# Half tiles of the output projection cut into steps of three matmuls and spread through the recurrence

## The chip, the cores and the metric

The kernel runs on one core of one Trainium2 chip. The time is the device time of one execution in microseconds. Before the change it was 2997.3 us, the median of 3 runs (2995.74 to 2998.14).

## What is computed

One layer of a hybrid decoder for 320 tokens (256 of a prompt, and 8 new tokens of each of 8 running sequences), width 2048, float32. It is a feed-forward block, a mixer, and a second feed-forward block. The mixer makes one input projection, runs sparse attention on one half of its width (8 tiles of 128 rows) and a gated linear recurrence with 8 heads on the other half, and merges both by one output projection:

```
a = rms_norm(o_att, attn_gain)
h = rms_norm(o_hg, hg_gain) * silu(og)
y = concatenate([a, h]) @ w_out
```

The recurrence goes over the prompt in 4 chunks of 64 tokens and hands a state of 128x128 per head from chunk to chunk. For the sample tokens each head updates 8 states, one per sequence.

## The kernel before, in words

Tokens lie along the free dimension (320 columns), features along the 128 partitions. A float32 weight is split into a rounded part (`hi`) and a rest (`lo`), and a product is three matmuls of the type fp32r: hi by hi, hi by lo, lo by hi. All of the work of this change lies between the attention and the second feed-forward block.

**The output projection** has 32 half tiles (`N_OUT`). Half tile i makes output tile i % 16 from input tiles 0 to 7 (the attention's, i below 16) or 8 to 15 (the recurrence's). Its weights are 128x1024: SyncE loads them into one of four `oraw` buffers (`out_load`), ScalarE writes `ohi` (`act_out`, line 1693), VectorE writes `olo` (`dve_out`, line 1697), TensorE runs 8 steps of three matmuls of 320 columns into `bank[i % 2]` (`pe_out`, lines 1716 to 1718), and VectorE adds the bank to `xt` (`dve_out_evict`, line 1705). `ohi`, `olo` and the bank are double buffered, so half tile i waits for the eviction of i-2 (`o_ev`) and for its own `olo` (`o_lo`).

**The recurrence** is laid out in 20 beats, and every engine walks through them in the same order by hand:
- even beats 0 to 8 are `pe_hgrn_scores(c)`: four parts of scores (line 1731; 16 columns each for the prompt's chunks, one part of 64 columns for the sample), then 8 transposes (line 1738). VectorE makes their inputs in `dve_decays` and `dve_decayed` (lines 1799 to 1822) and masks their results in `dve_masked` (line 1834), ScalarE makes the exponentials and copies the transposed keys to `kst` (line 1785).
- odd beats 1 to 7 are `pe_hgrn_results(c)`: for 8 heads a matmul with the masked scores (line 1751) and, from chunk 1 on, one with the state (line 1753), then 8 matmuls for the state's update (line 1758). VectorE copies the results and updates the state (`dve_results`, lines 1845 to 1855).
- beats 10 to 17 are `pe_head(h)` for the sample tokens: one matmul with the masked scores (line 1874), 8 of 8 columns with the states (line 1876), two of 512 columns for the update (line 1885). From beat 12 on comes `pe_head_sum` (line 1923, 320 columns, sum of squares of head b-12). Behind that sum follow the root on ScalarE (line 1929), reciprocal, scale and gate on VectorE (`dve_head_scale`, lines 1934 to 1939), and the split into `xh` (line 1680) and `xl` (GpSimd, line 1684), which half tiles 16 and above read.

TensorE's instructions are one queue in this order, with float32 matmuls of the recurrence recorded as two instructions each. The table `OUT_AT` says behind which beat a whole half tile is issued: half tiles 0 to 10 behind beats 0 to 10, 11 to 15 behind beats 12, 14, 17, 18 and 19. Half tiles 16 to 31 follow behind the last beat.

Of the kernel before, what the change touches and what calls it, by code (L numbers as in the profile page):

```python
# [22 lines left out]
KT = D // P  # L23
# [12 lines left out]
HG = 8  # L36
# [13 lines left out]
N_OUT = 2 * KT  # L50
# [36 lines left out]
def build(nc, io, scr):  # L87
    ctx = ExitStack()
    with ctx:
# [10 lines left out]
        s = Sems(lambda n: ctx.enter_context(nc.semaphore(n)))  # L100
# [968 lines left out]
            sp.dma_start(io["o_hgrn_sample"][0, :, h].rearrange("b d e -> d b e"), s0[h % SLOTS][:, :, :]  # L1069
                         ).then_inc(s[f"sn_out{h % SLOTS}"], 16)  # L1070

        OUT_AT = {**{b: b for b in range(11)}, 12: 11, 14: 12, 17: 13, 18: 14, 19: 15}
        BEAT_OF = {i: b for b, i in OUT_AT.items()}
        BEATS = 20

        def out_buffer(i):
            return (i + 2) % 4
# [8 lines left out]
        def mix_sync(sp):  # L1086

            for i in range(2):
                out_load(sp, i)
            sp.wait_ge(s["s_o"], 4 * NB + 1)  # L1090
            sp.dma_start(xt[:, :, :], scr["x"]).then_inc(s["xt_ld"], 16)
            for i in range(2, 4):
                out_load(sp, i)
            sp.wait_ge(s["tile_done"], IN0 + N_IN + 2)
            for h in range(SLOTS):
                state_in(sp, h)
            for b in range(BEATS):
                if b == 9:
                    sp.wait_ge(s["h_st"], 4)
                    sp.dma_start(io["o_hgrn_prompt"][0, 0].rearrange("h d e -> d h e"), st[:, :, :]).then_inc(s["y_out"], 16)  # L1100
                if b >= 11 and b - 11 < HG:
                    state_out(sp, b - 11)
                if b >= 12 and SLOTS <= b - 12 + SLOTS < HG:
                    state_in(sp, b - 12 + SLOTS)
                if b in OUT_AT and OUT_AT[b] + 5 < N_OUT:
                    i = OUT_AT[b]
                    if i == 0:
                        out_load(sp, 4)
                    out_load(sp, i + 5)
            for i in range(21, N_OUT):  # L1110
                out_load(sp, i)
            for k in range(SLOTS):
                sp.wait_ge(s[f"sn_out{k}"], 16 * (HG // SLOTS))
# [590 lines left out]
                dve.wait_ge(s["xt_ld"], 16)  # L1704
            dve.tensor_tensor(xt[:, m, :], xt[:, m, :], bank[i % 2][:, 0:T], ALU.add).then_inc(s["o_ev"], 1)

        def pe_out(pe, i):
            pe.wait_ge(s["o_lo"], i + 1)
            if i >= 2:
                pe.wait_ge(s["o_ev"], i - 1)  # L1710
            for k in range(8):
                x = 8 * (i // KT) + k
                if i % KT == 0:
                    pe.wait_ge(s["x_lo"], x + 1)
                c = slice(k * P, (k + 1) * P)
                pe.matmul(bank[i % 2][:, 0:T], ohi[:, i % 2, c], xh[:, x, :], start=k == 0, stop=False)  # L1716
                pe.matmul(bank[i % 2][:, 0:T], ohi[:, i % 2, c], xl[:, x, :], start=False, stop=False)  # L1717
                mm = pe.matmul(bank[i % 2][:, 0:T], olo[:, i % 2, c], xh[:, x, :], start=False, stop=k == 7)  # L1718
            mm.then_inc(s["o_done"], 1)


        def pe_hgrn_scores(pe, c):
            a = bank[2]
            if c:
                pe.wait_ge(s["h_am"], 4 * c)
            for k in range(parts(c)):
                pe.wait_ge(s["h_mul2"], 4 * c + k + 1)
                d, q = keys_of(c, k), part(c, k)
                nk = d.shape[2]
                for h in range(HG):  # L1730
                    mm = pe.matmul(a[0:nk, h * 64 + q.start:h * 64 + q.stop], d[:, h, :], dq_[:, c % 2, h, q],
                                   start=True, stop=True)
                mm.then_inc(s["h_a"], 1)
            pe.wait_ge(s["h_ks"], c + 1)
            if c:
                pe.wait_ge(s["h_kst"], 2 * c)
            for h in range(HG):
                tr = pe.transpose(bank[3 + h // 4][0:64, (h % 4) * P:(h % 4 + 1) * P], ks_[:, c % 2, h, :], ident[:, :])
            tr.then_inc(s["h_kt"], 1)

        def pe_hgrn_results(pe, c):
            half = 64 * (c % 2)
            r, i = slice(half, half + 64), c // 2
            pe.wait_ge(s["h_am"], 4 * c + 4)
            pe.wait_ge(s["h_kst"], 2 * c + 2)
            if c:
                pe.wait_ge(s["h_o"], c)
                pe.wait_ge(s["h_st"], c)
            for h in range(HG):
                o = bank[5][:, h * 64:(h + 1) * 64]  # L1750
                mm = pe.matmul(o, vt[r, i, h * P:(h + 1) * P], am[r, h, :], start=True, stop=c == 0)
                if c:
                    mm = pe.matmul(o, st[:, h, :], qi_[:, c % 2, h, :], start=False, stop=True)
            mm.then_inc(s["h_op"], 1)
            if c == 0:
                pe.wait_ge(s["o_rt"], 1)
            for h in range(HG):
                mm = pe.matmul(bank[6 + h // 4][:, (h % 4) * P:(h % 4 + 1) * P], kst[r, h * P:(h + 1) * P],
                               vt[r, i, h * P:(h + 1) * P], start=True, stop=True)
            mm.then_inc(s["h_ds"], 1)  # L1760

        def act_decays(act, c):
            for k in range(parts(c)):
# [101 lines left out]
        def pe_head(pe, h):  # L1865
            wait_state(pe, h)
            if h == 0:
                pe.wait_ge(s["h_o"], 4)
                pe.wait_ge(s["h_am"], 17)
                pe.wait_ge(s["h_kst"], 10)  # L1870
            if h >= 2:
                pe.wait_ge(s["h_oe"], h - 1)
            o = head_bank(h)
            pe.matmul(o, vt[0:64, 2, h * P:(h + 1) * P], am[0:64, h, :], start=True, stop=False, skip_group_check=True)
            for b in range(NB):
                mm = pe.matmul(o[:, TS * b:TS * b + TS], s0[h % SLOTS][:, b, :], qi_[:, 0, h, TS * b:TS * b + TS],  # L1876
                               start=False, stop=b == NB - 1, skip_group_check=True)
            mm.then_inc(s["h_so"], 1)
            pe.wait_ge(s["h_vm"], h + 1)
            if h:  # L1880
                pe.wait_ge(s["h_sn"], 2 * h)
            else:
                pe.wait_ge(s["h_st"], 4)
            for k in range(2):
                mm = pe.matmul(bank[6 + k][:, :], kst[0:64, h * P:(h + 1) * P],  # L1885
                               vm_[:, h % 2, 4 * k:4 * k + 4, :].rearrange("p b e -> p (b e)"), start=True, stop=True)
            mm.then_inc(s["h_sd"], 1)

        def dve_head(dve, link, h):
            slot = s0[h % SLOTS]  # L1890
# [51 lines left out]
        def mix_pe(pe):  # L1942
            pe_in(pe)
            pe.wait_ge(s["ev"], EV_IN)
            pe.wait_ge(s["s_o"], 4 * NB + 1)
            pe_values_turned(pe)
            pe_att_sums(pe)
            pe.wait_ge(s["hv_eva"], 3)
            pe.wait_ge(s["hv_evd"], 3)
            for b in range(BEATS):  # L1950
                if b < 2 * (NC + 1):
                    if b % 2 == 0:
                        pe_hgrn_scores(pe, b // 2)
                    elif b // 2 < NC:
                        pe_hgrn_results(pe, b // 2)
                elif b - 10 < HG:
                    pe_head(pe, b - 10)
                if b >= 12:
                    pe_head_sum(pe, b - 12)
                if b in OUT_AT:  # L1960
                    pe_out(pe, OUT_AT[b])
            for i in range(KT, N_OUT):
                pe_out(pe, i)

        def mix_act(act):
# [9 lines left out]
            for x in range(8):  # L1975
                act_mixed_hi(act, x)
            for b in range(BEATS + 1):
                if b in OUT_AT:
                    act_out(act, OUT_AT[b] + 1)
                if b < 2 * (NC + 1):  # L1980
                    if b % 2 == 0:
                        if b // 2 < NC:
# [24 lines left out]
        def mix_dve(dve):  # L2007
# [8 lines left out]
            dve_att_scale(dve)  # L2016
            dve_decayed(dve, link, 0)
            for b in range(BEATS):
                if b < 2 * NC:
                    if b % 2 == 0:  # L2020
                        dve_decays(dve, b // 2 + 1)
                    else:
                        dve_decayed(dve, link, b // 2 + 1)
                if b in OUT_AT:
                    i = OUT_AT[b]
                    if i:
                        dve_out_evict(dve, i - 1)
                    dve_out(dve, i + 1)
                if b < 2 * (NC + 1):
                    if b % 2 == 0:  # L2030
                        dve_masked(dve, b // 2)
                    elif b // 2 < NC:
                        dve_results(dve, link, b // 2)
                if 0 <= b - 10 < HG:
                    dve_head(dve, link, b - 10)
                if 0 <= b - 12 < HG:
                    dve_head_scale(dve, link, b - 12)
# [257 lines left out]
```

## Time and profile before

| what | value |
|---|---|
| median of 3 runs | 2997.3 us |
| the profiled execution's own time | 2994.87 us |
| its span, first to last instruction | 2993.1 us |
| TensorE busy | 2918.4 us (98%) |
| VectorE busy | 1478.4 us (49%) |
| ScalarE busy | 969.5 us (32%) |
| mean granted TensorE clock | 0.973 |

A busy TensorE is not a TensorE at its full rate: a matmul counts as busy at half clock too, and it is then busy for twice as long. The granted clock is 1.00 at 2.4 GHz and 0.50 at 1.2 GHz. Rows of the timeline give the start from the span's start in us, the duration in us, the engine, the line, the operation with the tiles it writes and reads, its shape and how many were merged into the row.

### The profile page before, as it was taken

The page shows a single profiled execution, that of the slowest core. Times are in us where ns is not written, and L with a number is a line of the kernel's source. Part 1 is how long each engine was busy: PE and PEld are TensorE (multiplying, and loading weights), DVE is VectorE, ACT ScalarE, POOL GpSimd, SP SyncE. Part 2 cuts the span into 40 slices and gives each one's busy share as a digit, 9 for nine tenths or more (in the row PEclk, how much of TensorE's full clock was granted, in tenths as well). Part 3 has the DMA queues.
Part 4 walks back from the last instruction along what each step waited for, and adds up shares of the span by engine and source line. Part 5 has one row for each costly group of instructions (what it writes and reads, how often), then busy time and mean ns, then how long its engine had stood idle before and what let it go on. Part 6 is the DMA issues. An engine that isn't in the chain of part 4 may idle for free.

```text
span 2993.1 us, 46760 instructions
## 1 busy us (share of the span) xinstructions
PE 2918.4 (98%) x18952; PEld 2761.7 (92%) x18952; DVE 1478.4 (49%) x1828; ACT 969.5 (32%) x1097; POOL 130.5 (4%) x193
## 2 busy tenths in 40 slices
PE   8999999999999999999999978999999999999999
PEld 5778999999999999997878868789999999999999
DVE  3424444434444444456666657575544434444433
ACT  3423233223323233333332243234333222332222
POOL 2110000000000010110000001121000000000000
PEclk9999999999999999999999987789999999999999
DMA  8364555455554454553236641335554455455454
GB/s 214 98 195 127 148 147 164 126 147 168 154 148 146 125 165 154 186 162 103 100 126 215 202 155 43 101 118 162 154 153 141 125 148 173 144 154 147 122 147 140
DMA packets 637320, 437.45 MB, mean 146 GB/s; under 512 B 20109, under 2 KB 621901, under 8 KB 629661
## 3 DMA queue, kind: packets, MB, share of 16 engines
q1 hardware_dynamic: 634210, 419.13, 46.7%
q0 software_dynamic: 2608, 13.71, 1.5%
q10 hardware_dynamic: 380, 2.93, 0.3%
q8 instruction: 83, 1.36, 0.2%
q14 instruction: 39, 0.32, 0.0%
HBM read 422.33 MB, written 21.65 MB: 148 GB/s over the span
## 4 chain that ended last, share of the span: by engine, by line
PE 95%; DVE 3%; ACT 1%; issue 1%; DMA 0%; ACTq 0%; DVEq 0%
PE bank L410 21%; PE bank L411 21%; PE bank L412 21%; PE bank L746 4%; PE bank L748 4%; PE bank L747 4%; PE bank L671 2%; PE bank L673 2%; PE bank L672 2%; PE bank L1356 2%; PE bank L1716 1%; PE bank L1717 1%; PE bank L1718 1%; PE bank L1185 1%; PE bank L1885 1%; PE bank L1876 1%
## 5 line engine op out<-in xcount | busy, mean ns | idle before, releaser
L410 PE MATMUL bank<-xh,whi 128*128 128x320 f32 x2816 | 871.4, 309 | 1.1 <-DVE wlo L324 1.1
L411 PE MATMUL bank<-xl,whi 128*128 128x320 f32 x2816 | 871.2, 309 | 0.0
L412 PE MATMUL bank<-xh,wlo 128*128 128x320 f32 x2816 | 871.2, 309 | 0.0
L324 DVE TENSOR_TENSOR wlo<-wraw,whi 128x2048 fp32r<-128x2048 f32 (+1 forms) x305 | 612.5, 2008 | 487.5 <-ACT whi L320 486.3
L320 ACT ACTIVATE whi<-wraw 128x2048 fp32r<-128x2048 f32 (+1 forms) x305 | 513.2, 1683 | 718.5 <-PE bank L412 718.5
L410 PEld LDWEIGHTS bank<-xh,whi 128*128 128x128 f32 x2816 | 529.5, 188 | 2.0 <-issue 1.9
L411 PEld LDWEIGHTS bank<-xl,whi 128*128 128x128 f32 x2816 | 529.4, 188 | 0.0
L412 PEld LDWEIGHTS bank<-xh,wlo 128*128 128x128 f32 x2816 | 529.4, 188 | 0.0
L410 PE MATMUL bank<-hh,whi 128*128 128x320 f32 x1408 | 436.9, 310 | 9.2 <-DVE hl L378 9.2
L411 PE MATMUL bank<-hl,whi 128*128 128x320 f32 x1408 | 436.4, 310 | 0.0
L412 PE MATMUL bank<-hh,wlo 128*128 128x320 f32 x1408 | 436.4, 310 | 0.0
L410 PEld LDWEIGHTS bank<-hh,whi 128*128 128x128 f32 x1408 | 265.5, 189 | 10.2 <-DVE hl L378 10.2
L746 PE MATMUL bank<-xh,whi 128*128 128x320 f32 (+1 forms) x848 | 272.1, 321 | 2.4 <-DVE wlo L731 1.3
L411 PEld LDWEIGHTS bank<-hl,whi 128*128 128x128 f32 x1408 | 265.5, 189 | 0.0
L412 PEld LDWEIGHTS bank<-hh,wlo 128*128 128x128 f32 x1408 | 265.5, 189 | 0.0
L747 PE MATMUL bank<-xl,whi 128*128 128x320 f32 (+1 forms) x848 | 263.5, 311 | 0.0
L748 PE MATMUL bank<-xh,wlo 128*128 128x320 f32 (+1 forms) x848 | 263.4, 311 | 0.0
L340 ACT ACTIVATE sg<-tg 128x320 f32<-128x320 f32 x88 | 41.5, 472 | 449.7 <-DVE tg L362 449.6
L746 PEld LDWEIGHTS bank<-xh,whi 128*128 128x128 f32 (+1 forms) x848 | 159.7, 188 | 27.1 <-issue 24.1
L726 ACT ACTIVATE whi<-wraw 128x2048 fp32r<-128x2048 f32 x52 | 99.4, 1912 | 251.4 <-PE bank L748 245.0
L362 DVE TENSOR_TENSOR tg<-bank,rs 128x320 f32<-128x320 f32 x88 | 43.3, 492 | 242.2 <-PE bank L412 242.2
L747 PEld LDWEIGHTS bank<-xl,whi 128*128 128x128 f32 (+1 forms) x848 | 159.9, 189 | 0.7
(338 smaller groups left out, 3041.7 us busy)
## 6 DMA issues: line engine op xcount, KB each, us to landing
wraw<-in_w_ffn_gate_up SPq DMA_DIRECT2D x176, 1024.0 KB, 5.4
wraw<-in_w_ffn_down SPq DMA_DIRECT2D x128, 704.0 KB, 4.5
wraw<-in_w_mix SPq DMA_DIRECT2D x52, 1024.0 KB, 4.9
pages<-in_cache_cmp SPq DMA_DIRECT2D x128, 128.0 KB, 2.1
oraw<-in_w_mix_out SPq DMA_DIRECT2D x32, 512.0 KB, 3.4
k_sel<-in_slc_k SPq DMA_DIRECT2D x64, 128.0 KB, 2.0
s_v<-in_slc_v SPq DMA_DIRECT2D x64, 128.0 KB
o_win_sample<-in_state_win_kv POOLq DMA_DIRECT2D x8, 1008.0 KB, 16.3
```

Source lines behind the costliest of these rows:

```text
L320: act.activation(whi[:, a % 2, 0:size], wraw[:, a % RAW, 0:size], ACT.Copy).then_inc(s["hi_ready"], 1)
L324: dve.tensor_tensor(wlo[:, a % 2, 0:size], wraw[:, a % RAW, 0:size], whi[:, a % 2, 0:size].bitcast(F32), ALU.subtract).then_inc(s["lo_read ...
L410: pe.matmul(b, whi[:, a % 2, c], h[:, kk, :], start=first, stop=False)
L411: pe.matmul(b, whi[:, a % 2, c], lo_[:, kk, :], start=False, stop=False)
L412: mm = pe.matmul(b, wlo[:, a % 2, c], h[:, kk, :], start=False, stop=end)
L671: pe.matmul(bank[b0 + et][:, :], w1h[:, j, r, e], hi, start=(j, r) == (0, 0), stop=False)
L672: pe.matmul(bank[b0 + et][:, :], w1h[:, j, r, e], lo, start=False, stop=False)
L673: mm = pe.matmul(bank[b0 + et][:, :], w1l[:, j, r, e], hi, start=False, stop=(j, r) == (7, 1))
L726: act.activation(whi[:, g % 2, 0:size], wraw[:, a % 2, 0:size], ACT.Copy).then_inc(s["hi_ready"], 1)
L746: pe.matmul(o, whi[:, g % 2, c], xh[:, k, :], start=k == 0, stop=False)
L747: pe.matmul(o, whi[:, g % 2, c], xl[:, k, :], start=False, stop=False)
L748: mm = pe.matmul(o, wlo[:, g % 2, c], xh[:, k, :], start=False, stop=k == KT - 1)
```

## The change

`OUT_AT` goes. The 16 half tiles that read the attention's part become 128 steps of three matmuls, and `STEPS_AT` says how many of them belong to each beat. `pe_out_steps(pe, b, part, nparts)` issues a share of a beat's steps; it is called at three or four places inside a beat: after each part of the scores but the first and after the transposes, in the middle and at the end of both matmul groups of the results, and in a head after line 1876, between and after the two matmuls of line 1885, and after the sum. Splitting, loading and evicting of a half tile follow in the beat after the one in which TensorE ends the half tile two before it (`split_at`) or the half tile itself (`evict_at`); on VectorE they now stand ahead of `dve_decays` and `dve_decayed`.

```diff
@@ -1069,9 +1069,16 @@
             sp.dma_start(io["o_hgrn_sample"][0, :, h].rearrange("b d e -> d b e"), s0[h % SLOTS][:, :, :]
                          ).then_inc(s[f"sn_out{h % SLOTS}"], 16)
 
-        OUT_AT = {**{b: b for b in range(11)}, 12: 11, 14: 12, 17: 13, 18: 14, 19: 15}
-        BEAT_OF = {i: b for b, i in OUT_AT.items()}
         BEATS = 20
+        STEPS_AT = [6, 7] * 5 + [7] * 8 + [4, 3]
+        assert sum(STEPS_AT) == 8 * KT
+        done_before = [sum(STEPS_AT[:b]) // 8 for b in range(BEATS + 1)]
+
+        def split_at(b):
+            return range(done_before[b - 1] + 2 if b else 1, done_before[b] + 2)
+
+        def evict_at(b):
+            return range(done_before[b - 1] if b else 0, done_before[b])
 
         def out_buffer(i):
             return (i + 2) % 4
@@ -1102,12 +1109,11 @@
                     state_out(sp, b - 11)
                 if b >= 12 and SLOTS <= b - 12 + SLOTS < HG:
                     state_in(sp, b - 12 + SLOTS)
-                if b in OUT_AT and OUT_AT[b] + 5 < N_OUT:
-                    i = OUT_AT[b]
-                    if i == 0:
-                        out_load(sp, 4)
-                    out_load(sp, i + 5)
-            for i in range(21, N_OUT):
+                if b == 0:
+                    out_load(sp, 4)
+                for i in split_at(b):
+                    out_load(sp, i + 4)
+            for i in range(done_before[BEATS - 1] + 6, N_OUT):
                 out_load(sp, i)
             for k in range(SLOTS):
                 sp.wait_ge(s[f"sn_out{k}"], 16 * (HG // SLOTS))
@@ -1704,11 +1710,12 @@
                 dve.wait_ge(s["xt_ld"], 16)
             dve.tensor_tensor(xt[:, m, :], xt[:, m, :], bank[i % 2][:, 0:T], ALU.add).then_inc(s["o_ev"], 1)
 
-        def pe_out(pe, i):
-            pe.wait_ge(s["o_lo"], i + 1)
-            if i >= 2:
-                pe.wait_ge(s["o_ev"], i - 1)
-            for k in range(8):
+        def pe_out(pe, i, k0=0, k1=8):
+            if k0 == 0:
+                pe.wait_ge(s["o_lo"], i + 1)
+                if i >= 2:
+                    pe.wait_ge(s["o_ev"], i - 1)
+            for k in range(k0, k1):
                 x = 8 * (i // KT) + k
                 if i % KT == 0:
                     pe.wait_ge(s["x_lo"], x + 1)
@@ -1716,11 +1723,20 @@
                 pe.matmul(bank[i % 2][:, 0:T], ohi[:, i % 2, c], xh[:, x, :], start=k == 0, stop=False)
                 pe.matmul(bank[i % 2][:, 0:T], ohi[:, i % 2, c], xl[:, x, :], start=False, stop=False)
                 mm = pe.matmul(bank[i % 2][:, 0:T], olo[:, i % 2, c], xh[:, x, :], start=False, stop=k == 7)
-            mm.then_inc(s["o_done"], 1)
+            if k1 == 8:
+                mm.then_inc(s["o_done"], 1)
+
+        def pe_out_steps(pe, b, part, nparts):
+            n0 = sum(STEPS_AT[:b]) + STEPS_AT[b] * part // nparts
+            n1 = sum(STEPS_AT[:b]) + STEPS_AT[b] * (part + 1) // nparts
+            while n0 < n1:
+                n = min(n1, 8 * (n0 // 8) + 8)
+                pe_out(pe, n0 // 8, n0 % 8, n - 8 * (n0 // 8))
+                n0 = n
 
 
         def pe_hgrn_scores(pe, c):
-            a = bank[2]
+            a, b = bank[2], 2 * c
             if c:
                 pe.wait_ge(s["h_am"], 4 * c)
             for k in range(parts(c)):
@@ -1731,15 +1747,20 @@
                     mm = pe.matmul(a[0:nk, h * 64 + q.start:h * 64 + q.stop], d[:, h, :], dq_[:, c % 2, h, q],
                                    start=True, stop=True)
                 mm.then_inc(s["h_a"], 1)
+                if k:
+                    pe_out_steps(pe, b, k - 1, 4)
+            if c == NC:
+                pe_out_steps(pe, b, 0, 2)
             pe.wait_ge(s["h_ks"], c + 1)
             if c:
                 pe.wait_ge(s["h_kst"], 2 * c)
             for h in range(HG):
                 tr = pe.transpose(bank[3 + h // 4][0:64, (h % 4) * P:(h % 4 + 1) * P], ks_[:, c % 2, h, :], ident[:, :])
             tr.then_inc(s["h_kt"], 1)
+            pe_out_steps(pe, b, *((3, 4) if c < NC else (1, 2)))
 
         def pe_hgrn_results(pe, c):
-            half = 64 * (c % 2)
+            half, b = 64 * (c % 2), 2 * c + 1
             r, i = slice(half, half + 64), c // 2
             pe.wait_ge(s["h_am"], 4 * c + 4)
             pe.wait_ge(s["h_kst"], 2 * c + 2)
@@ -1751,13 +1772,19 @@
                 mm = pe.matmul(o, vt[r, i, h * P:(h + 1) * P], am[r, h, :], start=True, stop=c == 0)
                 if c:
                     mm = pe.matmul(o, st[:, h, :], qi_[:, c % 2, h, :], start=False, stop=True)
+                if h == 3:
+                    pe_out_steps(pe, b, 0, 4)
             mm.then_inc(s["h_op"], 1)
+            pe_out_steps(pe, b, 1, 4)
             if c == 0:
                 pe.wait_ge(s["o_rt"], 1)
             for h in range(HG):
                 mm = pe.matmul(bank[6 + h // 4][:, (h % 4) * P:(h % 4 + 1) * P], kst[r, h * P:(h + 1) * P],
                                vt[r, i, h * P:(h + 1) * P], start=True, stop=True)
+                if h == 3:
+                    pe_out_steps(pe, b, 2, 4)
             mm.then_inc(s["h_ds"], 1)
+            pe_out_steps(pe, b, 3, 4)
 
         def act_decays(act, c):
             for k in range(parts(c)):
@@ -1876,6 +1903,7 @@
                 mm = pe.matmul(o[:, TS * b:TS * b + TS], s0[h % SLOTS][:, b, :], qi_[:, 0, h, TS * b:TS * b + TS],
                                start=False, stop=b == NB - 1, skip_group_check=True)
             mm.then_inc(s["h_so"], 1)
+            pe_out_steps(pe, 10 + h, 0, 4)
             pe.wait_ge(s["h_vm"], h + 1)
             if h:
                 pe.wait_ge(s["h_sn"], 2 * h)
@@ -1884,7 +1912,10 @@
             for k in range(2):
                 mm = pe.matmul(bank[6 + k][:, :], kst[0:64, h * P:(h + 1) * P],
                                vm_[:, h % 2, 4 * k:4 * k + 4, :].rearrange("p b e -> p (b e)"), start=True, stop=True)
+                if k == 0:
+                    pe_out_steps(pe, 10 + h, 1, 4)
             mm.then_inc(s["h_sd"], 1)
+            pe_out_steps(pe, 10 + h, 2, 4)
 
         def dve_head(dve, link, h):
             slot = s0[h % SLOTS]
@@ -1953,12 +1984,14 @@
                         pe_hgrn_scores(pe, b // 2)
                     elif b // 2 < NC:
                         pe_hgrn_results(pe, b // 2)
+                    else:
+                        pe_out_steps(pe, b, 0, 1)
                 elif b - 10 < HG:
                     pe_head(pe, b - 10)
                 if b >= 12:
                     pe_head_sum(pe, b - 12)
-                if b in OUT_AT:
-                    pe_out(pe, OUT_AT[b])
+                if b >= 10:
+                    pe_out_steps(pe, b, *((3, 4) if b - 10 < HG else (0, 1)))
             for i in range(KT, N_OUT):
                 pe_out(pe, i)
 
@@ -1975,8 +2008,8 @@
             for x in range(8):
                 act_mixed_hi(act, x)
             for b in range(BEATS + 1):
-                if b in OUT_AT:
-                    act_out(act, OUT_AT[b] + 1)
+                for i in split_at(b) if b < BEATS else ():
+                    act_out(act, i)
                 if b < 2 * (NC + 1):
                     if b % 2 == 0:
                         if b // 2 < NC:
@@ -2016,16 +2049,15 @@
             dve_att_scale(dve)
             dve_decayed(dve, link, 0)
             for b in range(BEATS):
+                for i in split_at(b):
+                    dve_out(dve, i)
+                for i in evict_at(b):
+                    dve_out_evict(dve, i)
                 if b < 2 * NC:
                     if b % 2 == 0:
                         dve_decays(dve, b // 2 + 1)
                     else:
                         dve_decayed(dve, link, b // 2 + 1)
-                if b in OUT_AT:
-                    i = OUT_AT[b]
-                    if i:
-                        dve_out_evict(dve, i - 1)
-                    dve_out(dve, i + 1)
                 if b < 2 * (NC + 1):
                     if b % 2 == 0:
                         dve_masked(dve, b // 2)
```

## Rows read from the trace of the kernel before

**Rows 1.** The page: busy time by engine, and the granted clock in 40 slices.

```profile
PE 2918.4 (98%) x18952; PEld 2761.7 (92%) x18952; DVE 1478.4 (49%) x1828; ACT 969.5 (32%) x1097; POOL 130.5 (4%) x193
...
PEclk9999999999999999999999987789999999999999
```

**Rows 2.** Waits of PE from 1800 to 1992 us: releaser, us, times, longest.

```profile
PE bank L1731 <- DVE dk L1818: 11.6, 3, 9.5
PE bank L1716 <- POOL xl L1684: 0.6, 1, 0.6
```

**Rows 3.** Stretches on PE: length, busy (x instructions), granted clock, DMA share, GB/s.

```profile
1812.96:1833.44 20.48, 20.48 (x188) 1.00 0.25 78
1833.44:1847.10 13.66, 13.66 (x52) 0.50 0.11 40
...
1860.75:1867.58 6.83, 6.83 (x29) 0.50 0.16 62
...
1881.23:1891.47 10.24, 10.24 (x41) 0.50 0.14 51
...
1956.32:1976.80 20.48, 20.48 (x57) 0.50 0.28 87
...
1802.20:1812.96 10.76, 8.46 (x79) 0.50 0.01 2
1812.96:1976.80 163.84, 163.84 (x917) 0.74 0.27 85
```

**Rows 4.** Timeline of PE, recurrence on the prompt.

```profile
1802.20 0.59 PE L1731 MATMUL bank<-dq,dk 128*16 128x16 f32 x16 [9.48 <-DVE dk L1818]
...
1819.32 0.41 PE L1716 MATMUL bank<-xh,ohi 128*128 128x320 f32 x1
1819.57 0.30 PE L1717 MATMUL bank<-xl,ohi 128*128 128x320 f32 x1
...
1822.79 0.31 PE L1718 MATMUL bank<-xh,olo 128*128 128x320 f32 x1
1823.03 2.83 PE L1731 MATMUL bank<-dq,dk 128*16 128x16 f32 x64
1825.79 1.06 PE L1738 MATMUL bank<-ident,ks 128*64 128x128 f32 x8
...
1830.31 0.43 PE L1751 MATMUL bank<-am,vt 64*128 64x64 f32 x2
1830.67 0.44 PE L1753 MATMUL bank<-qi,st 128*128 128x64 f32 x2
...
1837.96 3.78 PE L1758 MATMUL bank<-vt,kst 64*128 64x128 f32 x16
1841.67 0.63 PE L1716 MATMUL bank<-xh,ohi 128*128 128x320 f32 x1
1842.10 0.47 PE L1717 MATMUL bank<-xl,ohi 128*128 128x320 f32 x1
```

**Rows 5.** Timeline of PE, heads of the sample tokens.

```profile
1913.52 1.95 PE L1876 MATMUL bank<-qi,s 128*128 128x8 f32 x16
...
1957.34 3.58 PE L1876 MATMUL bank<-qi,s 128*128 128x8 f32 x16
1960.85 3.78 PE L1885 MATMUL bank<-vm,kst 64*128 64x512 f32 x4
...
1973.76 1.44 PE L1923 MATMUL bank<-osq_h,ones 128*128 128x320 f32 x2
```

**Rows 6.** Timeline of DVE.

```profile
1975.79 2.15 DVE L1934 RECIPROCAL ors_h<-ort_h 128x320 f32<-128x320 f32 x1 [0.57 <-ACT ort_h L1929]
...
1980.68 1.23 DVE L1697 TENSOR_TENSOR olo<-oraw,ohi 128x1024 fp32r<-128x1024 f32 x1 [0.67 <-ACT ohi L1693]
...
1989.29 0.49 DVE L1939 TENSOR_TENSOR proj<-proj 128x320 f32<-128x320 f32 x1
```

**Rows 7.** Timeline of POOL.

```profile
1990.37 0.87 POOL L1684 TENSOR_TENSOR xl<-proj,xh 128x320 fp32r<-128x320 f32 x1 [3.02 <-ACT xh L1680]
```

## The prediction

> **What bounds the kernel now.** I read the page first. TensorE is busy for 98% of the span, so only three things can move the time: its work, its clock, and idle time of TensorE itself. The reader sees in the slices that the granted clock is 9 tenths or more nearly everywhere and sinks to 7 and 8 in slices 24 to 27 [rows 1]. That is the place that the change touches: the beats of the recurrence lie between 1802 and 1991 us.
>
> Second I asked who TensorE waits for there. Only the first scores wait, 11.6 us for VectorE; 9.5 of that is ahead of the first part and the rest lies between the parts of beat 0 [rows 2, 4]. After that it is never out of work: 163.84 us of busy time in 163.84 us. But the mean granted clock of that stretch is 0.74 [rows 3]. With levels of 1.00 and 0.50 alone, that makes 163.84 x 0.26 x 2 = 85 us at the half level, 1.2 GHz. At 2.4 GHz that work would take half as long, so the low clock costs 42.6 us. This is the prize. VectorE, ScalarE and the loads are not what sets this stretch.
>
> Third I asked for the stretches one by one. The clock held from 1812.96 to 1833.44, fell to 0.50 until 1847.10, and fell again at 1860.75, at 1881.23 and, over several heads, from 1956.32 to 1976.80. In each of them TensorE is busy all the time [rows 3]. So it isn't idleness that costs the clock here, but kinds of work. In the timeline, the clock fell 3.1 us into the sweep of lines 1751 and 1753 that starts at 1830.31, and came back 5.4 us after the wide matmuls (320 columns) began at 1841.67 [rows 3, 4]. I call a matmul of 320 columns wide and everything else of the recurrence narrow.
>
> **The change, part by part.** The amount of arithmetic stays. 128 steps are issued before as after; 13 of them move from behind the heads (half tiles 14 and 15, and part of 13) into earlier beats. What changes is the company in which each step runs.
>
> *Price of pieces.* At full clock 24 wide matmuls take 3.5 us (1819.32 to 1822.79), 0.15 each, so a step takes 0.44; at half clock 0.8. The scores of a chunk take 2.83 and the transposes about 0.8 to 1.06. A sweep takes 0.36 for two records, 5.8 for its 32; line 1758 takes 3.78 at half clock [rows 4] and, as I take it, half of that at full. A head's line 1876 takes 1.95 at full and 3.58 at half, line 1885 takes 3.78 and the sum 1.44 at half [rows 5]; I take half of that at full clock.
>
> *Clock in the beats of the prompt.* Before, one sweep is followed by the update and then by 24 wide matmuls without a break, and within those the clock comes back. After, a sweep has one step of 0.44 us in its middle. I take it that this doesn't save the clock, and that it falls 4.4 us into the sweep, about midway between the 3.1 us of the first one and its end at 5.8. Then, at half clock: 2 us of the sweep's full-rate work become 3.5, the six steps left in the beat take 4.8, line 1758 takes 3.8. In that 12 us no more than two steps (1.6 us) stand together; the rest is narrow. I expect no return there. In the even beat behind, the scores with their steps come first and then the transposes with two more steps. The nearest row is beat 0: at half clock, scores, transposes and the first wide matmuls ended with the clock back at 1812.96 [rows 3]. So I put the return about 4.5 us into the even beat. This makes 16 us at half clock for each of chunks 1 and 2, 12 for chunk 3 (a single dense part of scores follows it), and 8 for chunk 0, whose sweep is half as long and may or may not lose the clock: 52 us, where before it was 31 (13.66, 6.83 and 10.24, [rows 3]).
>
> *Clock in the heads.* At half clock a head is 0.7 (line 1874, taken as twice the 0.36 of two records) + 3.58 + 3.78 + 1.44 and 7 steps of 0.8, 15 us; at full it is 7.9. The lone head-with-sum beats from 1956.32 to 1976.80 never got the clock back until the wide matmuls after them [rows 3]. After the change two steps, the sum and two steps stand together, 4.6 us of 320 columns at half clock. I expect the return there in most heads, and the next fall right in the next head's line 1876 and what follows, because over 2 us of line 1876 with 8 columns follow, the kind of work that ran at 0.50 from 1956.32 on. Of a head some 3.5 us then run at full clock and the other 4.4 of 7.9 at half, which is 8.2 us. One head in ten missing its return adds 1.3: 9.5 us x 8 = 76, where before it was 54 (85 less 31).
>
> *Sum of the clock.* 52 + 76 + 4 (below) - 85 = 47 us more at half clock, at half their length 23 us. The scores aren't slowed by the half clock: 16 records took 0.59 us there, while at full clock 64 take 2.83 [rows 4]. About 6 us of the 47 are such, so I take 3 off: **+20 us**. Bounds: the clock comes back as early as before (0), or every second head misses its return (+25 more).
>
> *More changes between kinds.* The first wide matmul after a narrow one takes 0.25 us to the next start instead of 0.15, and from the last wide to the first narrow it is 0.24 [rows 4]: 0.18 per run of wide matmuls, at half clock more (0.43 for the first). Counting the places of the calls, there are about 67 runs after against 15 before: 52 x 0.2 = **+10 us**. Bounds: 4, if the switch hides under a load of weights, and 15 at half-clock prices.
>
> *Idle time.* In beat 0 three steps fill gaps between the parts of the scores: -1. Results of a chunk now stand two steps behind the transposes, not eight, while VectorE has to mask and ScalarE to copy `kst`: at half clock covered, at full clock up to 1 us a chunk: +1 in all. At the end: before, from the end of head 7's update at 1973.76 the chain of three rounds of reciprocal, scale and gate, with a split and an eviction between them, ends at 1991.24 with the last `xl` [rows 5, 6, 7]. 17.5 us, filled by 31 steps and the sums. After, only 18 steps and three sums stand there, 10.5 us at full and 12.5 us with a part at half clock, and the chain, one split and one eviction (1.23 + about 0.5) shorter, still takes 16. TensorE waits 3.5 us ahead of the last steps of half tile 16; before, the gaps there were 0.6. That is **+3** with the first two. The clock falls in such a wait (the 4 us above). What hides this today is half tiles 13 to 15, and that cover is gone.
>
> *Loads.* The 512 KB loads of `oraw` keep their number and their release (`olo` of the buffer's last user), behind the same loads and stores of states in SyncE's queue, and TensorE had no wait for them [rows 2]. 0. Splits on ScalarE and VectorE keep their number; they stand ahead of `dve_decays` instead of behind it, with about a beat to spare. 0.
>
> *Sum.* 20 + 10 + 3 = 33. The profiled execution took 2994.9 us, of which 2993.1 are its span and 1.8 lie around it and stay. 2994.9 + 33 = 3028; the median of the runs lies 2.4 us above the profiled one, so **3030 us**.
>
> **The rivals.**
> *Even mixing holds the clock (10%).* Averaged over a pair of beats, wide work is a third of the time, and from 1812.96 to 1833.44 a mix with 0.7 us more wide work per beat held 1.00 [rows 3]. If it holds everywhere, 42.6 us come back, less 10 for the runs and 5.6 for the tail, which is longer at full clock: 2997.3 - 27 = 2970. It decides if the sweeps, with one step in them, keep the clock; against it speak the three stretches at 0.50 that begin in sweeps [rows 3].
> *The clock is low about as long as before (20%).* Falls and returns shift but sum to 85 us. Then runs and tail are left: +13, 3010. The Trainium skill, page "TensorE: Matmul & The Clock Gate", section "Why this matters for your kernels", names idle gaps between bursts as what costs the clock; by that rule a reordering without idle would change nothing of it, which is this case. The trace disagrees that idleness is needed: 0.50 at 13.66 us busy of 13.66 [rows 3].
> *A partial gain (5%).* The heads, where steps are densest, hold the clock (-76 + 10), the prompt's beats don't: 52 + 10 + 4 - 85 = -19 at half clock, -10, and +13 for the rest: 3000.
> *Likeliest (65%)*: 3030, own range 3014 to 3055.
>
> **How the numbers follow.** The range takes the second rival in and leaves out the first and the edge of the third: 3004 to 3055. 0.2% is 6 us and is about what a measurement of this kernel can tell from no change. Faster by more: the first rival and the edge of the third, 0.12. Within: the rest of the third and a little of the second, 0.06. Slower: 0.82, the likeliest case and nearly all of the second rival.
>
> **What would show each step.** In the profile after: granted clock of the stretch of the beats (about 0.65 to 0.70, not 0.74 or more) and the time from the first transposes to the end of half tile 16 (some 210 us, against 180); a fall in each sweep and a return only behind the next scores; in each head one fall and one return at the sum; pitch of the first wide matmul of a run 0.1 us above the rest; a wait of line 1716 for `xl` of some us where half tile 16 ends. Wrong would be a clock of 1.00 through the sweeps, or returns inside the results' beats.

## The result

The changed kernel takes 3039.1 us (median of 4 runs, 3033.3 to 3044.0) against 2997.7 us of the kernel before (now the median of 4 runs): ratio 1.0146, 95% interval 1.0133 to 1.0160. The prediction was 3030, range 3004 to 3055. The page of the profile after, the lines that answer to [rows 1]:

```profile
PE 2960.2 (97%) x18952; PEld 2785.0 (92%) x18952; DVE 1478.8 (49%) x1828; ACT 970.2 (32%) x1097; POOL 129.5 (4%) x193
...
PEclk9999999999999999999999976679999999999999
```

The count of matmuls is the same, VectorE and ScalarE work as long as before, TensorE is busy for 42 us more, and the clock sinks deeper, to 6 tenths, in the slices of the recurrence.

Waits of PE in the changed kernel from 1795 to 2045 us, the answer to [rows 2]:

```profile
PE bank L1747 <- DVE dk L1845: 10.7, 2, 9.5
PE bank L1723 <- POOL xl L1690: 4.2, 2, 2.5
PE bank L1772 <- issue: 0.5, 2, 0.3
```

Stretches on PE, the answer to [rows 3] (length, busy with count, granted clock, DMA share, GB/s):

```profile
1816.69:1833.76 17.07, 16.74 (x153) 1.00 0.10 32
1833.76:1861.06 27.30, 27.30 (x145) 0.50 0.12 39
1861.06:1864.48 3.42, 3.23 (x20) 1.00 0.00 0
1864.48:1891.78 27.30, 27.30 (x145) 0.50 0.06 20
1891.78:1895.20 3.42, 3.42 (x21) 1.00 0.02 5
1895.20:1912.26 17.06, 17.06 (x70) 0.50 0.09 31
...
1946.40:1949.81 3.41, 3.41 (x22) 1.00 0.50 144
1949.81:1956.64 6.83, 6.83 (x18) 0.50 0.10 31
...
1960.05:1970.29 10.24, 10.24 (x25) 0.50 0.31 97
...
2021.49:2031.73 10.24, 7.87 (x48) 1.00 0.14 53
...
1802.45:2034.33 231.88, 226.00 (x1088) 0.64 0.22 66
```

The last row runs from the first score to the last step of half tile 16, as this one does in the kernel before:

```profile
1802.20:1991.40 189.20, 186.29 (x1086) 0.75 0.26 81
```

The stretch grew by 42.7 us, the whole span by 44.3. Time at half clock is 2 x (1 - clock) x length. The half-clock stretches between these ends add up to 167.0 us now and 96.1 before, 71 more. Behind the end of the stretch the changed kernel has another 4.2 us of it (up to 2038.56), so it is 75 more in all, and half of that is 37.6. Idle time went from 2.9 to 5.9 us: 3. What is left of the 44.3, 3.7 us, is the cost of switching between kinds of matmul less the narrow work that the half clock doesn't fully double. Most of the loss, 37.6 of 44.3 us, goes with the clock.

The first sweep that loses the clock and its return, in the changed kernel (timeline of PE; only some rows are shown, and only the first matmul of a step):

```profile
1830.73 0.31 PE L1723 MATMUL bank<-xh,ohi 128*128 128x320 f32 x1
1831.67 0.40 PE L1772 MATMUL bank<-am,vt 64*128 64x64 f32 x2 [0.33 <-issue]
...
1834.89 0.61 PE L1723 MATMUL bank<-xh,ohi 128*128 128x320 f32 x1
1835.96 0.69 PE L1772 MATMUL bank<-am,vt 64*128 64x64 f32 x2
...
1842.60 2.07 PE L1782 MATMUL bank<-vt,kst 64*128 64x128 f32 x8
...
1850.40 1.46 PE L1747 MATMUL bank<-dq,dk 128*16 128x16 f32 x32
...
1852.90 1.46 PE L1747 MATMUL bank<-dq,dk 128*48 128x16 f32 x16
...
1858.98 1.91 PE L1758 MATMUL bank<-ident,ks 128*64 128x128 f32 x8
1860.54 0.62 PE L1723 MATMUL bank<-xh,ohi 128*128 128x320 f32 x1
```

The sweep begins at 1831.67 and the clock is gone at 1833.76. The step in its middle (1834.89) runs at half clock and doesn't bring it back. The rest of the results' beat and all scores and transposes of the next (1850.40 to 1860.54) pass before the clock is back at 1861.06, and in the next sweep it is gone again 3.4 us later.

### The profile page after: what moved, and what is told of

Read it like the earlier page. It is cut to its first block, busy times and chain, and to the rows that moved or that the text cites. A ratio compares the mean times of both kernels' runs of the same rounds, so it can differ in the third digit from the quotient of the medians.

```text
span 3037.4 us, 46764 instructions
## 1 busy us (share of the span) xinstructions
PE 2960.2 (97%) x18952; PEld 2785.0 (92%) x18952; DVE 1478.8 (49%) x1828; ACT 970.2 (32%) x1097; POOL 129.5 (4%) x193
## 4 chain that ended last, share of the span: by engine, by line
PE 95%; DVE 3%; ACT 1%; issue 1%; DMA 0%; ACTq 0%; DVEq 0%
PE bank L410 20%; PE bank L411 20%; PE bank L412 20%; PE bank L746 4%; PE bank L748 4%; PE bank L747 4%; PE bank L671 2%; PE bank L673 2%; PE bank L672 2%; PE bank L1723 2%; PE bank L1362 2%; PE bank L1724 1%; PE bank L1725 1%; PE bank L1191 1%; PE bank L1913 1%; PE bank L2208 1%
```

## The experiments

All are made from the changed kernel and compute the same outputs. "Before" in their ratios is the kernel before, run beside them on the same chip (medians 2995.2 to 2995.4). The changed kernel was timed on another occasion, beside 2997.7 of the kernel before, so a difference to it is good to about 2 us. The granted clock and the span of a whole execution give its time at half clock in the same way as above: 2 x 0.027 x 2993 = 162 us for the profiled execution before, 237 for the one after. This counts the whole kernel, with some 66 us outside of the recurrence. A clock has three digits, so such a number is good to 3 us.

### All steps of a beat in one run

```diff
         def pe_out_steps(pe, b, part, nparts):
+            if part != nparts - 1:
+                return
+            part, nparts = 0, 1
```

> All steps of a beat are issued in one run at the end of the beat; the number of steps in each beat, and everything on the other engines, stays as in the changed kernel. Theory A (the clock: an even mix can't bring it back once it is lost): 7 steps in one run bring it back within most beats, so time at half clock falls from 157 us to about 100, worth 28 us, and 47 fewer runs of wide matmuls are worth up to 9: 3000 to 3012 us. Theory B (the cost is that of switching between kinds of matmul, the clock is incidental): the time also falls, in proportion to the runs, but the time at half clock per beat stays about as it is; if a switch costs the 0.18 us of the prediction, it falls by 9 to 3030. Theory C (the wait at the tail): no change, 3039.

Measured: 2982.6 us (2980.6 to 2983.5), ratio to before 0.9955 (0.9938 to 0.9972), 56 us below the changed kernel and 13 below the one before. Clock 0.979, 125 us at half clock instead of 237. Half of 112 is 56: within the error of such a number the clock accounts for the whole difference. Theory A had the direction and not the size. B needs the time at half clock to stay as it is, and C no change: both are out. Stretches of this kernel:

```profile
1835.39:1845.63 10.24, 10.24 (x41) 0.50 0.00 0
...
1900.25:1903.66 3.41, 3.41 (x12) 0.50 0.57 172
1903.66:1917.31 13.65, 13.65 (x79) 1.00 0.49 149
```

The sweep of chunk 1 still loses the clock (first row), but 7 steps without a break, from 1840.36 on, bring it back inside the beat. In the heads it is lost for 3.4 us at a time only, with up to 13.65 us at full clock between. The same counts per beat, only bunched, beat the order before too.

### Steps where the work is narrowest

```diff
             for h in range(HG):
                 ...
-                if h == 3:
-                    pe_out_steps(pe, b, 0, 4)
+                pe_take(pe, (0, 2, 0, 2, 0, 2, 0, 0)[h])
 ...
             for b in range(NB):
                 mm = pe.matmul(o[:, TS * b:TS * b + TS], s0[h % SLOTS][:, b, :], ...
+                if b == 3:
+                    pe_take(pe, [4, 4, 4, 4, 4, 4, 4, 4][h])
```

`pe_take(pe, n)` issues the next n steps. One step is left behind the update, and three behind a head's update.

> The same number of steps in each beat as in the changed kernel, but put where the narrowest work is: in a sweep two steps after each second head, and in a head of the sample tokens four steps in the middle of the matmuls of 8 columns and three behind the update. About 53 runs of wide matmuls instead of 67. Theory A (what counts is that no stretch of narrow work is long): the clock holds through most heads and through the sweeps, may be lost in the updates between; half-clock time from 157 to about 80 us, 2995 to 3005 us. Theory B (switching): 3 us less, 3036. Theory C (tail): 3039 or a little more, as the heads are faster and the wait longer.

Measured: 2996.2 us, median of 10 executions; ratio 1.0016 (0.9998 to 1.0033). 43 us below the changed kernel, as theory A has it. Seven of them lie between 2994.8 and 2997.4 at a clock of 0.977 or 0.978, two at 3007 have 0.973 and the one at 3017 has 0.969. The profile has the clock at 1.00 for the 44.4 us from 1818.89, through the sweeps of chunks 0 and 1, loses it in the update of chunk 1 for 13.7 us, and has a fall of 27.3 us in the heads, where TensorE was idle for 2.4 us:

```profile
1924.71:1952.01 27.30, 24.89 (x73) 0.50 0.26 80
```

### Only the sweeps

The same edit of the results' beats, with the heads left as in the changed kernel.

> The changed kernel with only its beats of results rearranged: of their 7 steps six stand in the sweep (two after each second head) and one behind the update. The heads of the sample tokens stay as in the changed kernel. Theory A: the sweeps hold the clock or lose it late; time at half clock in the beats of the prompt falls from 89 us (three stretches and the start) to 40 or less, in the heads it stays at 65 to 80; 3010 to 3020. Theory B: 4 runs fewer, 3038. If only the heads mattered: 3039.

Measured: 3014.1 us (3010.2 to 3014.6), ratio 1.0063 (1.0048 to 1.0077): 25 us below the changed kernel. Six steps in the sweep and one behind the update, instead of one in the sweep's middle and six behind it, are worth that. Its clock holds through the sweeps of chunks 0 and 1 and falls in the update of chunk 1:

```profile
1818.64:1863.02 44.38, 43.45 (x367) 1.00 0.16 49
1863.02:1876.67 13.65, 13.65 (x96) 0.50 0.00 0
```

The heads lose the clock about once in each in its profile, as in the changed kernel.

### Built to hold the clock

6 steps in a beat of scores, 10 in one of results (two after heads 1, 3, 5 and 7 of the sweep, two behind the update), 6 in a head (four in the middle of the matmuls of 8 columns, two behind the update). The other engines do their share of half tile b in beat b, up to beat 10, at the places of the kernel before.

```diff
-        STEPS_AT = [6, 7] * 5 + [7] * 8 + [4, 3]
+        SPLIT_AT = {0: 1, 1: 2, 2: 3, 3: 4, 4: 5, 5: 6, 6: 7, 7: 8, 8: 9, 9: 10, 10: 11, 12: 12, 13: 13, 14: 14, 16: 15, 17: 16}
+        EVICT_AT = {1: 0, 2: 1, 3: 2, 4: 3, 5: 4, 6: 5, 7: 6, 8: 7, 9: 8, 10: 9, 12: 10, 13: 11, 14: 12, 16: 13, 17: 14}
 ...
+                pe_take(pe, (0, 2, 0, 2, 0, 2, 0, 2)[h])
```

> Built to hold the clock: beats of scores have 6 steps, beats of results 10 (two after each second head of the sweep, two behind the update), heads 6 (four in the middle of the matmuls of 8 columns, two behind the update), none behind the last head; VectorE, ScalarE and SyncE do their share of a half tile at the places of the kernel before. 55 runs of wide matmuls. Theory A: half-clock time below 40 us, so 22 us or more below the kernel before by the clock, less 7 for the runs, less about 10 of waits for VectorE (in the heads, and a longer one at the tail): 2980 to 2990. Theory B: 3030. Theory C: slower than the changed kernel by the longer wait at the tail, 3045.

Measured: 2973.8 us (2971.4 to 2979.2), ratio 0.9930 (0.9914 to 0.9947). In its profile the clock comes back 0.9 us into the short sweep of chunk 0 and stays at 1.00 through all other sweeps and every head. The second row is the fall at the tail:

```profile
1819.25:1966.02 146.77, 140.71 (x991) 1.00 0.32 101
1966.02:1972.85 6.83, 4.71 (x15) 0.50 0.18 56
```

Set this beside 163.84 us at 0.74 in [rows 3]. 0.985 of 2972 us makes 89 us at half clock, 73 less than before, worth 36; the kernel gained 22 us. Of the other 14, 6 are idle time (span less busy time of TensorE is 80.5 us, before 74.7), most of it waits for `xl` of half tile 16, 6.0 us against 0.6. Some 8 or 9 are left for 40 more runs and for narrow work that the half clock didn't double. In the first row TensorE is idle for 6.1 us, and the clock holds over it.

### More runs at the same clock

Made from the kernel built to hold the clock.

```diff
-                pe_take(pe, (0, 2, 0, 2, 0, 2, 0, 2)[h])
+                pe_take(pe, (1, 1, 1, 1, 1, 1, 1, 1)[h])
```

> The kernel built to hold the clock, with the 8 steps of a sweep issued one after each head instead of two after each second head: the same work in the same beats at 1.00 clock, but 16 more runs of wide matmuls (71 against 55). Theory A with the price of the prediction (0.18 us per run at full clock): 3 us more than the 2973.8 of the kernel it is made from, and the clock stays at 1.00 through the sweeps. Theory B (switching is the whole cost of the change, 41 us for 52 runs, 0.8 each): 13 us more. No price for a switch: no change.

Measured: 2996.9 us, median of 12 executions; ratio 0.9995 (0.9979 to 1.0011). That doesn't give the price of a run of wide matmuls. The executions fall in two groups, each with its clock:

```
2975.84 us clock 0.986    2976.04 us clock 0.985
2994.54 to 3000.40 us, the other ten, clock 0.976 or 0.977
```

One program, one order, and 21 us between its executions, which on record only the clock tells apart: 2 x 0.009 x 2985 is 54 us at half clock, and half of that 27, good to about 3. Its profiled execution belongs to the second group and held the clock through the sweeps of chunks 0 and 1 and lost it in that of chunk 2, for 54.6 us:

```profile
1816.34:1857.30 40.96, 40.29 (x335) 1.00 0.16 52
1857.30:1911.91 54.61, 54.61 (x247) 0.50 0.09 29
```

The two executions that kept it are 2 us above the 2973.8 of the kernel with 16 fewer runs, where 0.8 a run, which theory B needs, asks for 13. The other kernel's own executions lie 8 us apart, so the 2 us aren't clear of zero. Its timeline of PE has the price for a sweep:

```profile
1836.51 0.43 PE L1772 MATMUL bank<-am,vt 64*128 64x64 f32 x2
1836.88 0.43 PE L1774 MATMUL bank<-qi,st 128*128 128x64 f32 x2
1837.12 0.39 PE L1722 MATMUL bank<-xh,ohi 128*128 128x320 f32 x1
...
1838.17 0.43 PE L1772 MATMUL bank<-am,vt 64*128 64x64 f32 x2
```

The two steps take 1.05 us up to the next pair of narrow records, where six pitches of 0.147 are 0.88: 0.17, as in the prediction. But the pair ahead of them gives way after 0.24 us, where a pair followed by another pair takes 0.37 (first two rows). So in a sweep a run costs 0.04 to 0.05 net, and 16 more of them under 1 us. Among the scores it is more: in the changed kernel the single step between 1825.31 and 1825.95 takes 0.64 us instead of 0.44.

### The tail

```diff
-        STEPS_AT = [6, 7] * 5 + [7] * 8 + [4, 3]
+        STEPS_AT = [6, 7] * 5 + [5] * 3 + [6] * 5 + [10, 8]
```

> The changed kernel with its even spread, but 11 steps moved from the heads behind the last head (5 or 6 steps in a head instead of 7, then 10 and 8 instead of 4 and 3). Theory C (the wait of half tile 16 for the last input is what costs): the wait of 4.2 us goes to about 1 and the time falls by 3 or more. Theory A: the same 3 us are gained, but the clock is low for longer in the thinner heads; 3033 to 3045, no clear change.

Measured: 3036.0 us (3031.5 to 3041.9), against 3039.1 (3033.3 to 3044.0) of the changed kernel: no clear change. The wait for `xl` went, and this one came:

```profile
PE bank L1723 <- DVE xt L1711: 4.0, 1, 4.0
```

It is an eviction that stands behind two splits on VectorE. So this run doesn't settle what the tail is worth. The next two, at full clock, do.

> The kernel built to hold the clock, with 12 steps moved from heads 2 to 7 (4 instead of 6 in each) behind the last head (6 and 6). Theory A and C: the wait for the last inputs of half tile 16 falls from 6.0 us to about 1 to 2, the clock isn't lost there (3.4 us less), unless the thinner heads lose it; 2965 to 2969. If the wait is only moved (VectorE's chain sets the end): 2973.

The edit to the kernel built to hold the clock: steps behind the update in heads 0 and 1 only, then `(6, 6)` in beats 18 and 19, with the last splits and evictions moved back by one or two beats. Measured: 2968.0 us (2967.1 to 2969.8), ratio 0.9913 (0.9900 to 0.9925). The fall at the tail is 3.4 us long instead of 6.8, and the waits of line 1722 are 4.2 us instead of 6.3, now for a split on VectorE and no longer for `xl`:

```profile
1961.72:1965.13 3.41, 3.41 (x15) 0.50 0.35 136
...
PE bank L1722 <- DVE olo L1702: 4.2, 2, 3.7
```

> The same with 4 steps in every head and 8 and 8 behind the last. The first two heads have no sum of squares, so their narrow work has 4 wide steps only: theory A expects one fall of the clock there and none later, about 7 us at half clock, 2968 to 2974; if the four steps in the middle are enough everywhere, 2965.

Measured: 2967.9 us (2966.9 to 2978.9), ratio 0.9923 (0.9908 to 0.9938). The clock fell twice for 3.4 us, in the first two heads, which have no sum:

```profile
1902.59:1906.01 3.42, 3.42 (x16) 0.50 0.51 153
1909.42:1912.83 3.41, 3.41 (x15) 0.50 0.56 160
```

Both medians are 6 us better than that of the kernel with nothing behind the last head (2971.4 to 2979.2), which was timed on another chip. That is about what a filled tail is worth there. All sweeps of both have the order of that kernel, and the clock held through them in both profiles, so it isn't the chip that made the kernel with single steps lose it.

## Why the prediction was right, point by point

*The bound.* The time in this stretch was the work of TensorE at the granted clock. The profiled spans of the ten orders of the same matmuls lie 74 us apart (2966 to 3040). Half of each one's time at half clock taken off, they lie 15 apart (2912 to 2927). Those 15 are idle time, changes between kinds of matmul and narrow work; the kernel before has the least of them, and the orders with two steps after each second head of a sweep the most. So one of those takes 2996 us with 138 at half clock, where the kernel before takes 2995 with 162.

*The clock in the heads* was put at 76 us at half clock. Measured, from 1922.50 to 2021.49: 23.9 + 6.8 + 10.2 + 10.2 + 6.8 + 10.2 + 10.2 = 78.5. As forecast, it comes back around the sum or the steps behind it and is lost in the next head: 3.41 us at full clock each time. One return in eight was missed, that of head 0, where one in ten was put in.

*The clock in the beats of the prompt* is the term that was mis-sized: 52 us forecast, 71.7 measured (27.3, 27.3 and 17.1). The step that failed is "I put the return about 4.5 us into the even beat". It came 10.7 us into it (1850.40 to 1861.06), behind the transposes, and lasted 3.4 us. The row that the prediction called the nearest pointed there too: in beat 0 of the kernel before, the first score starts at 1802.20 and the clock is back at 1812.96, 10.8 us later, 8.5 of them busy [rows 3]. The prediction gives no working for its 4.5. On the other side chunk 0, for which 8 us were put in, kept the clock, from 1816.69 through all of beat 2 to 1833.76; but in beat 0 the clock was back 14.2 us behind the first score instead of 10.8. In the sweep the clock was lost earlier than the 4.4 us put in, at 2.1.

*The clock's total* was forecast at 47 us more and 20 us of time; measured 75 and 37.6. The 3 us taken off for scores that aren't slowed rest on a row that doesn't carry so far: with 16 stationary columns 16 records take 0.59 us at half clock, but with 48 they take 1.46 in the changed kernel (1852.90, above) and 0.89 at full clock:

```profile
1825.95 0.89 PE L1747 MATMUL bank<-dq,dk 128*48 128x16 f32 x16
```

*The runs* were put at +10 and *idle time* at +3. Idle time is 3.0. For runs the account leaves 3.7 us. Two reasons can be read in rows. A run in a sweep costs 0.04 to 0.05 us net and not 0.18. And "half its length" overstates the half clock's price for narrow work, since two records of a sweep take 0.36 us at full and 0.62 at half clock, not 0.72. The kernel built to hold the clock bears the second out: with 40 more runs than the kernel before and 73 us less at half clock, the same account leaves 9. An estimate from these two kernels together gives 0.14 us a run, 7 us for the 52, and takes 3 off the 37.6; no run measures either by itself. So the term of the clock was too small by 14 to 18 and that of the runs too large by 3 to 6. They partly cancelled, by luck, and 3030 lay 9 us low.

*The signs* that were named came: the granted clock of the stretch is 0.64 (0.65 to 0.70 forecast), the wait of `pe_out` for `xl` is 4.2 us, and no return lies inside a results' beat but the one of 1816.69, 0.9 us into that of chunk 0. A fall in each sweep was named too; that of chunk 0 had none. From the first transposes to the end of half tile 16 it took 222 us, not 210, and 183 before.

*The rivals.* Even mixing did not hold the clock; of the orders tried, the ones with two steps in the sweeps held it there. The clock was not low for about as long as before (167 us against 96 in the stretch). The heads did not hold it either. And it was lost at 1949.81 behind 3.41 us busy of 3.41, and stayed low for 27.30 busy of 27.30 elsewhere: the Trainium skill's rule on idle gaps (page "TensorE: Matmul & The Clock Gate", section "Why this matters for your kernels") names one way to lose it, and this trace shows another without an idle gap. What it is in narrow work that loses the clock, its columns, its contraction rows or its type, no run here tells apart.

## What to carry to other kernels

When TensorE is busy all the time and still slow, multiply out its clock before anything else: 2 x (1 - granted clock) x length is the time at half clock, and half of that, or a little less where the work is narrow, is what there is to gain. Wide work spread evenly among narrow work made the two slowest of the ten orders here: once the clock was lost, the mix took up to 27.3 us to bring it back. Try wide steps in the narrowest sweeps, two per 1.5 us of narrow work here, so that the clock isn't lost, or leave them bunched, so that it comes back; and time such an order over many executions, since one on the edge falls either way.

## What the runs showed of the hardware

One order of instructions gave 2976 us in two executions and 2995 to 3000 in ten, and the clock of the whole execution (0.986 or 0.977) told which. With two wide steps per two heads of a sweep the clock held in the profiled execution at 1.00 for 146.8 us; with one per head, the same share of wide work in finer pieces, ten of twelve executions had the lower clock, and the profiled one of them lost it in a sweep. And a float32 matmul of few columns isn't slowed twofold by the half clock: 0.36 at full and 0.62 us at half clock for two records of a sweep, 0.89 and 1.46 for 16 records of scores with 48 stationary columns.
